# A hybrid decoder step with 32 experts: weight places at multiples of 4096 bytes, transposed shift columns, and the first place refilled in halves

## The chip, the cores and the metric

The kernel runs on one core of one Trainium2 chip. The metric is the device time of one execution in microseconds (us), the median of several runs. A core has TensorE (PE; its weight loads are listed as PEld), VectorE (DVE), ScalarE (ACT), GpSimd (POOL) and SyncE (SP), which here issues nearly all DMAs. All arithmetic is in float32.

## What is computed

One layer for 256 prompt rows and 8 sample rows (264 tokens, width 1024): an adaLN-modulated norm, one wide projection, sliding-window attention beside an RWKV-7 mixer, then a mixture of experts, top 4 of 32:

```python
h  = rms_norm(x, norm1) * (1 + sc1) + sh1
q, k, v, p_rw, g_a, g_b = split(h @ w_in)
x  = x + gt1 * ((sigmoid(g_a) * (attn(q, k, v) @ w_pa) + sigmoid(g_b) * (rwkv7(p_rw) @ w_pb)) @ w_o)
h2 = rms_norm(x, norm2) * (1 + sc2) + sh2
logits = h2 @ w_router + b_router;  top_v, top_i = top_k(logits, 4);  gates = softmax(top_v)
for e in range(32):                       # each expert for the tokens that chose it
    u   = h2 @ w1[e] + b1[e]              # 1024 -> 2048
    act = min(u_glu, 7) * sigmoid(1.702 * min(u_glu, 7)) * (clip(u_lin, -7, 7) + 1)
    y  += gate_e * (act @ w2[e] + b2[e])  # 1024 -> 1024
x  = x + gt2 * y
```

One expert has 8 MB of w1 and 4 MB of w2; all 32 are read, 403 MB of the 467 MB that the execution moves.

## The kernel before

**Order of the work.** Up to some 340 us the kernel computes modulation, projections, attention, the RWKV scan, the mixer and the router. Then it gathers, expert by expert, up to 64 token rows (8 sample rows at fixed slots, 56 for prompt tokens), multiplies them by the expert's weights and adds the result back. The order of every engine is written out by hand; engines wait for each other through named semaphores.

**Chunks and places.** An expert's weights come in six chunks of 2 MB: c = 0 to 3 of w1, c = 4 and 5 of w2. On each of the 128 partitions a chunk is one run of 16384 bytes, in HBM as in SBUF. Chunks are counted through, n = 6 x expert + c. There are eight places: 0 to 5 in the tensor `ring` (which also takes the weights of the stages before), 6 and 7 in `arena`. For n = 8 and n = 17 a ninth place in two halves serves (`NINTH`, the end of `arena` and a part of `PH`). The first 24 chunks follow the list `FIRST_PLACES`; from n = 24 on chunk n takes place (n + 6) mod 8, in a loop over j.

Tensors lie in SBUF in the order of the `sb` calls, each rounded up to 32 bytes, and the first starts at byte 16512 = 4 x 4096 + 128 of its partition. So `ring` starts at 16512 and its six places, 16384 bytes apart, all 128 bytes behind a multiple of 4096; `arena` starts at 150528, 3072 bytes behind one.

**Queue of SP.** The loads are issued by SP in order. Chunks 0 to 8 go to places that the stages before have left (lines 412 to 434; place 5 waits for the last of gate2's matmuls). n = 9 to 23 (`first_load`, L421 and L426) and the loop (`load`, L441) wait through `slot_used` until TensorE has used the chunk that had the place: `w1_used` counts w1 chunks, `y2_done` w2 chunks. n = 9 takes place 0 and waits for the first chunk of expert 0; n = 10 waits for its second; n = 13 (place 4) waits for chunk 4 of expert 0; n = 24 (place 6) waits for n = 16, chunk 4 of expert 2.

**TensorE ahead of the first expert.** `gather` (L1481) picks the rows by one-hot matmuls; eight small matmuls (L1514) make the shift columns; `gather_transposed` (L1488); `gate2(11, range(2, KD))` (L1463), the last 48 matmuls of the modulation, after which place 5 is free; then `first_product` (L1554), where one chunk is 16 instructions (each float32 matmul is recorded as two). `second_product` (L1577) multiplies by w2. Row 8 of `XR[:, 2]` holds the prompt's shift, rows 0 to 7 what the sample rows add; the small matmuls multiply nine rows by a 9x9 matrix of an identity and a last row of ones, which adds and transposes at once. ScalarE copies the sample columns (L824) and the prompt's column, broadcast to 56 (L825), into `SHX`; VectorE adds `SHX` to the gathered rows (L2187, `xg_evac`), for which the first product waits.

Of the kernel before, what the change touches and what calls it, by code (L numbers as in the profile page):

```python
# [18 lines left out]
P = 128  # L19
D = 1024  # L20
KD = D // P
NP, NS = 256, 8
T = NP + NS
TILES = [(0, 128), (128, 128), (256, NS)]
HQ, HKV, HD, GQA = 8, 2, 64, 4
# [5 lines left out]
NE, FE, C = 32, 1024, 64  # L31
# [20 lines left out]
K_HH = K_SL + 32  # L52
K_BB = K_HH + HQ
K_S4 = K_BB + NS
K_SH = K_S4 + NE
K_COLS = K_SH + NS + 1


PARAMS = [("b_mod", 48), ("norm1", 8), ("norm2", 8), ("rw_mu", 14), ("rw_w0", 4), ("rw_a0", 4),
# [9 lines left out]
def constants():  # L69

    c = np.zeros((P, K_COLS), np.float32)
    p = np.arange(P)[:, None]
    m = np.arange(P)[None, :]
    c[:, K_ID:K_ID + P] = p == m
    c[:, K_II:K_II + P] = p % 64 == m % 64
    c[:, K_BO:K_BO + P] = p // 64 == m // 64
    c[:, K_ONE:K_ONE + P] = 1.0
    c[:, K_US:K_US + P] = p < m
    s, t = p % 64, np.arange(64)[None, :]
    c[:, K_M2:K_M2 + 64] = t > s  # L80
    c[:, K_M2 + 64:K_M2 + 128] = t >= s
    for i, b in enumerate(LEVELS):
        c[:, K_LV + 64 * i:K_LV + 64 * i + 64] = (t // b % 2 == 1) & (s // b == t // b - 1)
    slot = np.arange(2 * C) % C
    c[:, K_IO:K_IO + 2 * C] = np.where(slot < NS, -1e6, slot + 1)
    c[:, K_IE:K_IE + NE] = np.arange(NE)
    dist = WINDOW - np.arange(KEYS)
    half = NE // 2
    far = half + (np.log(np.maximum(dist, 1).astype(np.float32) / half) / np.log(128 / half) * half).astype(np.int32)
    bucket = np.where(dist < half, dist, np.minimum(far, NE - 1))  # L90
    c[:, K_HM:K_HM + 4] = (p % 2 == np.arange(4) // 2) & (p // 64 == np.arange(4) % 2)
    c[:, K_SL:K_SL + 32] = (p % 8 // 2 == np.arange(32) // 8) & (p // 8 % 8 == np.arange(32) % 8)
    c[:, K_HH:K_HH + HQ] = p % 8 == np.arange(HQ)
    c[:, K_BB:K_BB + NS] = p // 8 == np.arange(NS)
    c[:, K_S4:K_S4 + NE] = p % NE == np.arange(NE)
    c[:NS, K_SH:K_SH + NS] = np.eye(NS)
    c[NS, K_SH:K_SH + NS + 1] = 1.0
    c[:NE, K_OB:K_OB + KEYS] = np.arange(NE)[:, None] == bucket[None, :]
    return c

# [25 lines left out]
def build(nc, io):  # L126
    with ExitStack() as ctx:
        sem = Sems(nc, ctx)

        def sb(name, shape, dt=F32):  # L130
            return ctx.enter_context(nc.sbuf_tensor(name, shape, dt))


        ring = sb("ring", [P, 6, 8, 512])
        RZ = ring[:, RZ_SLOT:6, :, :].rearrange("p a b c -> p (a b c)")
        cst = sb("cst", [P, K_COLS])
        PH = sb("PH", [P, NCH * T + KD * T])
        PT, HTf = PH[:, 0:NCH * T], PH[:, NCH * T:NCH * T + KD * T]
        HT = HTf.rearrange("p (a b) -> p a b", b=T)
        arena = sb("arena", [P, 10 * 1024])  # L140
        SG, BM = arena[:, 0:16 * T], arena[:, 16 * T:16 * T + HQ * 2 * P]
        XM = arena[:, 16 * T + HQ * 2 * P:30 * T + HQ * 2 * P]
        XT = sb("XT", [P, KD, T])
        SQ = sb("SQ", [P, KD, T])
        XR = sb("XR", [P, 3, D])
        modT = sb("modT", [P, 48, 9])
        PC = sb("PC", [P, NPAR])
        b1T = sb("b1T", [P, 4, NE * 4])
        cT = sb("cT", [P, KD, 32])
        A1 = sb("A1", [P, KD, 9])  # L150
        RS = sb("RS", [P, T])
        SS = sb("SS", [P, 14, NS])
        dec = sb("dec", [P, 4, NS])
        brow = sb("brow", [NS * HQ, KEYS])
        sinkb = sb("sinkb", [P, HQ])
        sinkc = sb("sinkc", [NS * HQ, 1])
        tab = sb("tab", [NE, HQ])
        st = sb("st", [P, 82])
        pcol = sb("pcol", [P, 4, NCHUNK])

# [59 lines left out]
        GRB, SHX = [view(cT.rearrange("p a b -> p (a b)"), 0, 4, C), view(RS, 0, 4, C)], cst[:, K_M2:K_M2 + 512]  # L220
# [12 lines left out]
        tabx = view(SG, 0, NS * HQ)  # L233
        Qz = view(PT, NCH * T - 576, 576)
        pTs, PSf, OS = view(XRf, 2048, NS * HQ), view(XRf, 2112, NS * HQ)[0:NS], view(XRf, 2176, NS, HQ)
        epsc = sb("epsc", [P, 4])
        qk_eps, gn_eps, warm = epsc[:, 0:1], epsc[:, 1:2], epsc[0:1, 3:4]
        kvr = view(XRf, 10 * T, 2, P)
        MR, ML = RS[:, 0:P], RS[:, 0:2 * P]
# [4 lines left out]
        ps = ctx.enter_context(nc.psum_tensor("ps", [P, 8, 512], F32))  # L244
        ID = cst[:, K_ID:K_ID + P]
# [41 lines left out]
        def expert_chunk(e, c):  # L287
            return w1v[e, c] if c < 4 else w2v[e, c - 4]

        def slot_tile(slot, c):  # L290

            x = ring[:, slot, :, :].rearrange("p a b -> p (a b)") if slot < 6 else arena[:, (slot - 6) * 8 * 512:(slot - 5) * 8 * 512]
            return x.rearrange("p (k n) -> p k n", n=D if c in (4, 5) else 2 * FE)
# [9 lines left out]
        FIRST_PLACES = [n if n < 9 else n - 9 if n < 17 else 8 if n == 17 else n - 18 for n in range(24)]  # L303
# [15 lines left out]
        def slot_used(c, i):  # L319

            return (sem["w1_used"], 4 * i + c + 1) if c < 4 else (sem["y2_done"], 2 * i + c - 3)
# [43 lines left out]
        def _(sp):  # L365
# [7 lines left out]
            for g, (kind, src, j) in enumerate(stream):  # L373
                slot = slots_of[g]
# [65 lines left out]
                sp.wait_ge(*slot_used(back % 6, first + back // 6))  # L440
                sp.dma_start(slot_tile(slot, c), expert_chunk(e + h, c)).then_inc(sem[f"ring{slot}"], 16)  # L441

            for n in range(9, 24):
                m = user_before(n)
                sp.wait_ge(*slot_used(m % 6, m // 6))
                first_load(n)
# [133 lines left out]
        def _(act):  # L580
            chain = Chain(act, sem["act_chain"])
# [239 lines left out]
            act.wait_ge(sem["pos_done"], 2)  # L821
            shift = SHX.rearrange("p (b c) -> p b c", c=C)
            columns = ps[:, 1, 0:16 * KD].rearrange("p (b c) -> p b c", c=16)
            act.copy(shift[:, :, 0:NS], columns[:, :, 0:NS])  # L824
            act.copy(shift[:, :, NS:C], columns[:, :, NS:NS + 1].broadcast_to([P, KD, CP])).then_inc(sem["sqrt_done"], 1)  # L825

            act.wait_ge(sem["a_done"], a_end("mod11"))
# [42 lines left out]
        def _(pe):  # L870
# [640 lines left out]
            pe.wait_ge(sem["h2s_ready"], 1)  # L1511
            for b in range(KD):
                lo = b % 2 * 512 + b // 2 * P
                last = mm(ps[:, 1, 16 * b:16 * b + NS + 1], XR[0:NS + 1, 2, lo:lo + P], cst[0:NS + 1, K_SH:K_SH + NS + 1],  # L1514
                          start=True, stop=True)
            last.then_inc(sem["pos_done"], 1)
            pe.wait_ge(sem["xr_evac"], 1)
            gather_transposed()
# [15 lines left out]
            def landed(j, h, c):  # L1534

                if j is None:
                    slot, turns = first_place(6 * h + c)
                    count = 16 * (before[slot] + turns + 1) if slot < 8 else 32 * (turns + 1)
                else:
                    slot, turns = place(h, c)  # L1540
                    count = j * 48 + 16 * (before[slot] + FIRST_PLACES.count(slot) - 3 + turns + 1)
                return slot, count

            def first_product(j, h, ahead):

                for c in range(4):
                    slot, count = landed(j, h, c)
                    if c in ahead:
                        ahead[c]()
                    pe.wait_ge(sem[f"ring{slot}"], count)  # L1550
                    for k in (2 * c, 2 * c + 1):
                        for hh in range(2):
                            for lin in range(2):
                                last = mm(ps[64 * lin:64 * lin + 64, 2 + hh, :], XG[:, k % 4, k // 4, :],  # L1554
                                          slot_row(slot, c, k % 2, lin * FE + hh * 512),
                                          start=(k == 0), stop=(k == KD - 1))
                    last.then_inc(sem["w1_used"], 1)

            def hidden_transposed(i, hh):
# [171 lines left out]
        def _(dve):  # L1731
# [450 lines left out]
            chain(v.tensor_scalar(st[:, 81:82], st[:, 81:82], 1.0, None, ALU.subtract))  # L2182
            done(v.tensor_copy(rounds_i[:, 1:2], st[:, 81:82]), "rounds_ready", 1)

            dve.wait_ge(sem["sqrt_done"], 3)
            dve.wait_ge(sem["xg_done"], 1)
            v.tensor_tensor(XGf, ps[:, 5, :], SHX, ALU.add).then_inc(sem["xg_evac"], 1)  # L2187
            dve.wait_ge(sem["act_part"], 1)
# [75 lines left out]
            def bias_tables():  # L2264

                dve.wait_ge(sem["rows_moved"], 32)
                for s in range(2):
                    at = slice(64 * s + 32, 64 * s + 64)
                    last = v.tensor_tensor(B2G[at, :], B2R[at, :], G2[at, :], ALU.mult)
                last.then_inc(sem["rows_used"], 1)  # L2270
                dve.wait_ge(sem["rows_done"], 1)
                for s in range(2):
                    at = slice(64 * s + 32, 64 * s + 64)
                    last = v.tensor_copy(GB[at, 0:T], ps[at, 1, 0:T])
                last.then_inc(sem["rows_used"], 1)

            def sample_bias():

                dve.wait_ge(sem["rows_done"], 2)
                for s in range(2):  # L2280
                    at = slice(64 * s, 64 * s + NS)
                    last = v.tensor_tensor(YL[at, :], ps[at, 1, :], G2[at, :], ALU.mult)
                done(last, "rows_used", 3)
                for s in range(2):
                    at = slice(64 * s, 64 * s + NS)
                    v.tensor_tensor(SACC[at, :], YL[at, :], SACC[at, :], ALU.add)

            def sample_x():

                dve.wait_ge(sem["rows_done"], 3)  # L2290
                for s in range(2):
                    at = slice(64 * s, 64 * s + NS)
                    last = v.tensor_tensor(SACC[at, :], ps[at, 1, :], SACC[at, :], ALU.add)
                last.then_inc(sem["rows_used"], 1)
# [94 lines left out]
```

## Time and profile before

| | us |
|---|---|
| runs shown | 1274.0, 1273.28, 1273.55; median 1273.55 |
| profiled execution, its time | 1274.96 |
| its span, first to last instruction | 1273.1 |
| TensorE busy | 1199.9 (94%) |
| VectorE, ScalarE, GpSimd busy | 489.9, 265.6, 54.2 |

The span is what the trace covers; the profiled execution's own time is 1.86 us longer. Lines with an engine, an operation and `out<-in` name tensors of the program; L1554 is line 1554. SPq is SP issuing a DMA. "x16" is a number of instructions. PEclk is the clock that TensorE was granted, as a share of 2.4 GHz.

### The profile page before, as it was taken

How to read it: one execution, taken by the hardware profiler on the slowest of the kernel's cores; microseconds unless marked ns; L12 is line 12 of the kernel's file. 1: busy time of each engine (PE TensorE's matmuls, PEld its weight loads, DVE VectorE, ACT ScalarE, POOL GpSimd, SP SyncE). 2: the span in 40 equal slices, each digit the busy share in tenths (PEclk: the TensorE clock that was granted, in tenths of full speed). 3: DMA queues.
4: the chain of work that ended last, by engine and by line, in shares of the span. 5: the costliest groups of instructions: out<-in, count | busy, mean ns of one | idle time of the engine just before them, and what ended most of it. 6: DMA issues, size and time to landing. Idle time of an engine off the chain costs nothing.

```text
span 1273.1 us, 20304 instructions
## 1 busy us (share of the span) xinstructions
PE 1199.9 (94%) x8065; PEld 577.7 (45%) x8065; DVE 489.9 (38%) x1066; ACT 265.6 (21%) x496; POOL 54.2 (4%) x69
## 2 busy tenths in 40 slices
PE   7999999999999999999999999999999999999997
PEld 5887778788743333333333333333333333333333
DVE  3155756564433224432223333232232233333433
ACT  2013651120321112211112112111111112121110
POOL 0010624000000000000000000000000000000000
PEclk9999999999999999999999999999999999999999
DMA  9976332377699999999999999999999999999996
GB/s 359 370 275 249 115 105 70 102 253 312 250 389 424 412 427 429 430 429 430 428 431 430 430 430 429 430 430 429 430 430 429 430 430 430 429 429 429 429 430 257
DMA packets 57762, 467.23 MB, mean 367 GB/s; under 512 B 5229, under 2 KB 8561, under 8 KB 32602
## 3 DMA queue, kind: packets, MB, share of 16 engines
q1 hardware_dynamic: 55498, 461.08, 87.2%
q0 software_dynamic: 1664, 5.20, 1.5%
q8 instruction: 44, 0.72, 0.2%
q10 hardware_dynamic: 544, 0.13, 0.0%
q14 instruction: 12, 0.10, 0.0%
HBM read 463.91 MB, written 5.09 MB: 368 GB/s over the span
## 4 chain that ended last, share of the span: by engine, by line
PE 63%; DMA 30%; DVE 4%; ACT 2%; issue 1%; SPq 0%; DVEq 0%; POOL 0%
DMA ring<-in_w 29%; PE ps L1554 20%; PE ps L1577 11%; PE ps L970 5%; PE ps L1481 3%; PE ps L1504 3%; PE ps L1429 2%; PE ps L1397 2%; PE ps L960 2%; PE ps L1563 2%; PE ps L978 1%; PE ps L1488 1%; ACT PH L845 1%; PE ps L939 1%; PE ps L1280 1%
## 5 line engine op out<-in xcount | busy, mean ns | idle before, releaser
L1554 PE MATMUL ps<-ring,PH 128*64 128x512 f32 x1472 | 328.6, 596 | 26.5 <-DMA ring<-in_w 26.5
L2223 DVE TENSOR_TENSOR SQ<-ps,SQ 128x512 f32<-128x512 f32 x124 | 77.0, 684 | 415.1 <-PE ps L1504 414.9
L1554 PEld LDWEIGHTS ps<-ring,PH 128*64 128x64 f32 x1472 | 103.6, 137 | 243.6 <-issue 188.4
L1577 PE MATMUL ps<-ring,PH 128*64 128x512 f32 x736 | 163.0, 596 | 0.0
L840 ACT COPY PH<-ps 128x512 f32<-128x512 f32 x62 | 33.3, 589 | 579.6 <-PE ps L1554 579.6
L1554 PE MATMUL ps<-arena,PH 128*64 128x512 f32 x504 | 112.2, 594 | 7.6 <-DMA arena<-in_w 7.6
L1577 PEld LDWEIGHTS ps<-ring,PH 128*64 128x64 f32 x736 | 50.9, 137 | 95.7 <-issue 95.7
L1554 PEld LDWEIGHTS ps<-arena,PH 128*64 128x64 f32 x504 | 35.5, 137 | 82.2 <-issue 66.1
L970 PE MATMUL ps<-PH,ring 128*128 128x264 f32 x304 | 69.3, 388 | 0.2 <-issue 0.2
L2216 DVE TENSOR_TENSOR PH<-ps,XR 128x512 f32<-128x512 f32 x31 | 21.5, 692 | 108.2 <-PE ps L1577 108.2
L970 PEld LDWEIGHTS ps<-PH,ring 128*128 128x128 f32 x304 | 57.5, 190 | 10.6 <-issue 1.1
L1481 PE MATMUL ps<-XR,PH 128*64 128x512 f32 x256 | 62.0, 605 | 0.2 <-DVE PH L2164 0.2
L1504 PE MATMUL ps<-PH 64*128 64x512 f32 x248 | 61.6, 615 | 0.0
L1577 PE MATMUL ps<-arena,PH 128*64 128x512 f32 x248 | 55.0, 596 | 0.0
L960 PE MATMUL ps<-PH,ring 128*128 128x264 f32 x208 | 54.8, 404 | 0.1
L960 PEld LDWEIGHTS ps<-PH,ring 128*128 128x128 f32 x208 | 37.3, 191 | 7.9 <-issue 1.4
L840 ACT ACT_TABLE_LOAD x31 | 39.8, 1283 | 0.9 <-issue 0.4
L843 ACT ACT_TABLE_LOAD x31 | 39.8, 1283 | 0.5
L1504 PEld LDWEIGHTS ps<-PH 64*128 64x128 f32 x248 | 21.3, 185 | 39.8 <-issue 39.8
L1563 PEld LDWEIGHTS ps<-cst,PH 128*128 128x128 f32 x256 | 27.4, 140 | 25.9 <-ACT PH L840 24.3
L577 POOL TENSOR_TENSOR SQ<-PH,SQ 128x256 f32<-128x256 f32 x2 | 1.4, 717 | 829.2 <-ACT PH L865 829.2
L1563 PE MATMUL ps<-cst,PH 128*128 128x128 f32 x256 | 35.3, 280 | 0.7 <-ACT PH L840 0.7
(485 smaller groups left out, 1176.6 us busy)
## 6 DMA issues: line engine op xcount, KB each, us to landing
ring<-in_w SPq DMA_DIRECT2D x144, 2048.0 KB, 31.8
arena<-in_w SPq DMA_DIRECT2D x46, 2048.0 KB, 31.7
ring<-in_w_mod SPq DMA_DIRECT2D x12, 2048.0 KB, 15.2
ring<-in_w_in SPq DMA_DIRECT2D x8, 2048.0 KB, 11.8
ring<-in_w_o SPq DMA_DIRECT2D x2, 2048.0 KB, 11.1
ring<-in_w_in SPq DMA_DIRECT2D x2, 1024.0 KB, 18.1
ring<-in_w_pa SPq DMA_DIRECT2D x1, 2048.0 KB, 8.9
ring<-in_w_pb SPq DMA_DIRECT2D x1, 2048.0 KB, 9.2
```

The lines of the kernel that those rows point to most:

```text
L840: act.copy(UR[:, h, :].rearrange("p (f r) -> p f r", f=4), ps[:, 2 + h, :].rearrange("p (r f) -> p f r", f=4)).then_inc(sem["ur_evac"], 1)
L843: act.activation(US_, UG, ACT.Sigmoid, scale=1.702).then_inc(sem["us_ready"], 1)
L960: last = mm(ps[:, GATE_BANK[b], 0:T], w[:, k, s * P:s * P + P], HT[:, k, :], start=(k == 0), stop=(k == KD - 1))
L970: last = mm(bank[:, 0:T], w[:, k, s * P:s * P + P], HT[:, k, :], start=(k == 0), stop=(k == KD - 1))
L1397: last = mm(ps[:, k % 4, 0:T], w[:, i, k * P:k * P + P], (OA, OT)[q][:, i, :], start=(i == 0), stop=(i == 3))
L1429: last = mm(ps[:, 4 + k % 2, 0:T], w[:, i, (k % 4) * P:(k % 4) * P + P], HT[:, i, :], start=(i == 0), stop=(i == KD - 1))
L1481: last = mm(ps[64 * s:64 * s + 64, 0, :], OH[:, n, :], XR[:, n, s * 512:s * 512 + 512], start=(n == 0), stop=(n == 1))
L1504: last = mm(ps[:, banks[m][s], :], GT[64 * s:64 * s + 64, m * P:m * P + P], YS[64 * s:64 * s + 64, :], start=start, stop=True)
L1554: last = mm(ps[64 * lin:64 * lin + 64, 2 + hh, :], XG[:, k % 4, k // 4, :], slot_row(slot, c, k % 2, lin * FE + hh * 512), start=(k == 0), ...
L1563: last = tr(ps[:, 2 + hh, f * P:f * P + P], UR[:, hh, f * P:f * P + P], ID)
L1577: last = mm(ps[64 * hh:64 * hh + 64, 4, :], AC[:, f, :], slot_row(slot, c, f % 4, hh * 512), start=(f == 0), stop=(f == NF - 1))
L2223: v.tensor_tensor(acc, ps[:, banks[p // 2][p % 2], :], acc, ALU.add).then_inc(sem["comb_used"], 1)
```

## The change

- Five small tensors (`b1T`, `modT`, `dec`, `tab`, `epsc`; 3968 bytes together) are now laid ahead of `ring`, and `arena` right behind it. `ring` starts at byte 20480 = 5 x 4096, `arena` at 118784 = 29 x 4096, so that all eight places start at multiples of 4096.
- The eight small matmuls become eight transposes against the identity. The nine columns of constants go. ScalarE no longer copies the sample columns; VectorE adds the prompt's shift to them.
- n = 9 is loaded in two DMAs of 1 MB each. The first waits only for the first half of chunk 0 (k = 0, a new count of `rows_done`), the second for all of it. The counts on place 0's semaphore and on `rows_done` move accordingly.

```diff
-K_SH = K_S4 + NE
-K_COLS = K_SH + NS + 1
+K_COLS = K_S4 + NE
...
-    c[:NS, K_SH:K_SH + NS] = np.eye(NS)
-    c[NS, K_SH:K_SH + NS + 1] = 1.0
...
+        b1T = sb("b1T", [P, 4, NE * 4])
+        modT = sb("modT", [P, 48, 9])
+        dec = sb("dec", [P, 4, NS])
+        tab = sb("tab", [NE, HQ])
+        epsc = sb("epsc", [P, 4])
         ring = sb("ring", [P, 6, 8, 512])
+        arena = sb("arena", [P, 10 * 1024])
         RZ = ring[:, RZ_SLOT:6, :, :].rearrange("p a b c -> p (a b c)")
         cst = sb("cst", [P, K_COLS])
         PH = sb("PH", [P, NCH * T + KD * T])
...
-        arena = sb("arena", [P, 10 * 1024])
...
-            for n in range(9, 24):
+            for k in range(2):
+                sp.wait_ge(*((sem["rows_done"], 1) if k == 0 else slot_used(0, 0)))
+                sp.dma_start(slot_tile(0, 3)[:, k:k + 1, :], expert_chunk(1, 3)[:, k:k + 1, :]).then_inc(sem["ring0"], 16)
+            for n in range(10, 24):
...
-            act.copy(shift[:, :, 0:NS], columns[:, :, 0:NS])
             act.copy(shift[:, :, NS:C], columns[:, :, NS:NS + 1].broadcast_to([P, KD, CP])).then_inc(sem["sqrt_done"], 1)
...
-                last = mm(ps[:, 1, 16 * b:16 * b + NS + 1], XR[0:NS + 1, 2, lo:lo + P], cst[0:NS + 1, K_SH:K_SH + NS + 1],
-                          start=True, stop=True)
+                last = tr(ps[:, 1, 16 * b:16 * b + NS + 1], XR[0:NS + 1, 2, lo:lo + P], ID[0:NS + 1, 0:NS + 1])
...
+                    if slot == 0 and turns:
+                        count += 16
...
-                    count = j * 48 + 16 * (before[slot] + FIRST_PLACES.count(slot) - 3 + turns + 1)
+                    count = j * 48 + 16 * (before[slot] + FIRST_PLACES.count(slot) - 3 + turns + 1) + (16 if slot == 0 else 0)
...
+                        if j is None and (h, k) == (0, 0):
+                            last.then_inc(sem["rows_done"], 1)
...
             dve.wait_ge(sem["sqrt_done"], 3)
+            chain(v.tensor_tensor(shift[:, :, 0:NS], columns[:, :, 0:NS], shift[:, :, NS:2 * NS], ALU.add))
             dve.wait_ge(sem["xg_done"], 1)
```

The three waits of VectorE on `rows_done` become 2, 3 and 4 for 1, 2 and 3.

## Rows read from the trace of the kernel before

**Rows 1.** The page: span, then DMA share and GB/s in 40 equal slices.

```profile
span 1273.1 us, 20304 instructions
...
DMA  9976332377699999999999999999999999999996
GB/s 359 370 275 249 115 105 70 102 253 312 250 389 424 412 427 429 430 429 430 428 431 430 430 430 429 430 430 429 430 430 429 430 430 430 429 429 429 429 430 257
```

**Rows 2.** Busy time by stretch: length, engines (x instructions), PEclk, DMA share, GB/s.

```profile
700.00:800.00 100.00, 92.90 (x438) 32.49 (x440) 36.79 (x86) 19.38 (x30) 0.00 (x0) 1.00 1.01 430
```

**Rows 3.** The chain that ended last: start, duration, what.

```profile
450.40 1.92 PE ps L1504 x8
...
477.31 1.92 PE ps L1504 x8
...
1251.71 2.80 PE ps L1679 x12
```

**Rows 4.** Timeline of TensorE: start, duration, matmuls, in brackets the wait before.

```profile
723.63 3.65 PE L1554 MATMUL ps<-arena,PH 128*64 128x512 f32 x16 [1.20 <-DMA arena<-in_w]
...
748.10 3.65 PE L1554 MATMUL ps<-ring,PH 128*64 128x512 f32 x16 [0.78 <-DMA ring<-in_w]
752.99 3.65 PE L1554 MATMUL ps<-ring,PH 128*64 128x512 f32 x16 [1.24 <-DMA ring<-in_w]
...
840.74 3.65 PE L1554 MATMUL ps<-arena,PH 128*64 128x512 f32 x16 [1.19 <-DMA arena<-in_w]
...
870.09 3.65 PE L1554 MATMUL ps<-ring,PH 128*64 128x512 f32 x16 [1.23 <-DMA ring<-in_w]
```

**Rows 5.** Timeline of SP's queue: n = 13 and 14, n = 24 and 25.

```profile
379.47 3.76 SPq L421 DMA_DIRECT2D ring<-in_w  x2
...
433.45 3.74 SPq L441 DMA_DIRECT2D arena<-in_w  x2
```

**Rows 6.** Busy time by stretch around both releases (columns as in rows 2).

```profile
380.00:383.00 3.00, 3.00 (x16) 1.01 (x14) 0.09 (x1) 0.00 (x0) 0.00 (x0) 1.00 0.93 347
...
425.00:434.00 9.00, 8.68 (x46) 3.52 (x46) 7.73 (x18) 3.88 (x6) 0.00 (x0) 1.00 1.01 431
434.00:437.00 3.00, 3.00 (x18) 1.00 (x16) 0.28 (x1) 0.00 (x0) 0.02 (x1) 1.00 0.85 333
```

**Rows 7.** Timeline of all engines from the gather to the first product.

```profile
346.54 0.23 DVE L2157 SCALAR_TENSOR_TENSOR PH<-ps,PH 128x64 f32<-128x64 f32 x1 [0.88 <-PE ps L1474]
...
349.11 1.95 PE L1514 MATMUL ps<-cst,XR 9*128 9x9 f32 x16
...
351.20 0.54 ACT L825 COPY cst<-ps 128x448 f32<-128x448 f32 x1
351.57 2.29 PE L1463 MATMUL ps<-ring,cT 128*32 128x128 f32 x48
351.83 0.69 DVE L2187 TENSOR_TENSOR PH<-ps,cst 128x512 f32<-128x512 f32 x1 [2.39 <-ACT cst L825]
...
353.79 4.51 PE L1554 MATMUL ps<-ring,PH 128*64 128x512 f32 x16
...
358.94 7.09 PE L1554 MATMUL ps<-ring,PH 128*64 128x512 f32 x32
```

**Rows 8.** Timeline of TensorE: the transposes of the same shape at the start.

```profile
6.02 0.99 PE L892 MATMUL ps<-cst,arena 9*128 9x9 f32 x8 [6.02 <-DVE arena L1745]
```

**Rows 9.** Busy time microsecond by microsecond; the third last column is PEclk.

```profile
347.00:348.00 1.00, 0.84 (x8) 0.40 (x6) 0.96 (x4) 0.00 (x0) 0.00 (x0) 1.00 1.00 426
...
350.00:351.00 1.00, 1.00 (x11) 0.98 (x10) 0.00 (x0) 0.00 (x0) 0.00 (x0) 1.00 1.01 434
...
353.00:354.00 1.00, 1.00 (x19) 0.61 (x12) 0.86 (x4) 0.04 (x1) 1.00 (x2) 0.50 0.64 262
...
355.00:356.00 1.00, 1.00 (x6) 0.15 (x4) 0.62 (x5) 0.00 (x0) 0.00 (x0) 0.72 0.92 197
```

**Rows 10.** The chain, in the first stage: 64 modulation matmuls of L1463's shape.

```profile
46.48 1.89 PE ps L939 x64
```

More of the change, by code:

```diff
@@ L145, in build @@
         XR = sb("XR", [P, 3, D])
-        modT = sb("modT", [P, 48, 9])
         PC = sb("PC", [P, NPAR])
-        b1T = sb("b1T", [P, 4, NE * 4])
         cT = sb("cT", [P, KD, 32])
@@ L152, in build @@
         SS = sb("SS", [P, 14, NS])
-        dec = sb("dec", [P, 4, NS])
         brow = sb("brow", [NS * HQ, KEYS])
@@ L156, in build @@
         sinkc = sb("sinkc", [NS * HQ, 1])
-        tab = sb("tab", [NE, HQ])
         st = sb("st", [P, 82])
@@ L235, in build @@
         pTs, PSf, OS = view(XRf, 2048, NS * HQ), view(XRf, 2112, NS * HQ)[0:NS], view(XRf, 2176, NS, HQ)
-        epsc = sb("epsc", [P, 4])
         qk_eps, gn_eps, warm = epsc[:, 0:1], epsc[:, 1:2], epsc[0:1, 3:4]
@@ L2183, in _ @@
             done(v.tensor_copy(rounds_i[:, 1:2], st[:, 81:82]), "rounds_ready", 1)
+            shift = SHX.rearrange("p (b c) -> p b c", c=C)
+            columns = ps[:, 1, 0:16 * KD].rearrange("p (b c) -> p b c", c=16)
             dve.wait_ge(sem["sqrt_done"], 3)
+            chain(v.tensor_tensor(shift[:, :, 0:NS], columns[:, :, 0:NS], shift[:, :, NS:2 * NS], ALU.add))
             dve.wait_ge(sem["xg_done"], 1)
@@ L2270, in bias_tables @@
                 last.then_inc(sem["rows_used"], 1)
-                dve.wait_ge(sem["rows_done"], 1)
+                dve.wait_ge(sem["rows_done"], 2)
                 for s in range(2):
@@ L2277, in sample_bias @@
             def sample_bias():
-                dve.wait_ge(sem["rows_done"], 2)
+                dve.wait_ge(sem["rows_done"], 3)
                 for s in range(2):
@@ L2288, in sample_x @@
             def sample_x():
-                dve.wait_ge(sem["rows_done"], 3)
+                dve.wait_ge(sem["rows_done"], 4)
                 for s in range(2):
```

## The prediction, made before the changed kernel ran

> **What bounds the kernel now.** I read the page first, then the busy time by stretch, then the chain of waits, and last single instructions around the routing stage and the start of the stream of expert weights. On the page the reader is to see where the DMA line turns to 9 in every slice: from the thirteenth slice on, some 382 us, the core moves 412 to 431 GB/s and hardly anything else changes until the last slice [rows 1]. In a stretch of this stream TensorE still has pauses, 92.90 us busy in 100, while the DMA share is 1.01 [rows 2]. The chain says the same from the other side: where TensorE does not wait, one expert takes 477.31 - 450.40 = 26.91 us [rows 3]; the transfers for one expert take more, as the next view shows. So the stream of weights sets the end, and TensorE has about 2.3 us of slack in each expert.
>
> The pace of the stream is read from the starts of those matmuls that had waited for a transfer [rows 4]. From 723.63 to 752.99 and from 840.74 to 870.09 lie six transfers each, all into ring places: 58.71 / 12 = 4.893 us for one. From 752.99 to 840.74 lie three times six, each with four ring places and two arena places: 87.75 / 3 = 29.25, and (29.25 - 4 x 4.893) / 2 = 4.839 us for one into the arena. The two kinds differ by 0.054 us in every round, although size and source are alike. They differ in where they start: ring places 128 bytes, arena places 3072 bytes behind a multiple of 4096.
>
> What sets the stream's start? Its transfers wait for TensorE to give places back. Before n = 24 (first chunk of the fifth expert) the DMA engines are saturated, 1.01 and 431 GB/s; then there is a hole, 0.85 and 333 GB/s [rows 6], because SP could issue n = 24 only at 433.45, when the place was given back [rows 5]. The same happens on a smaller scale at n = 13: issued at 379.47 [rows 5], hole from 380 to 383 [rows 6]. From 353.79 to there TensorE runs experts without waiting for data. So the end is: TensorE's progress until the release for n = 24, then a saturated stream, then the tail. The last transfer that TensorE waits for is n = 189 (1251.71 [rows 3]); behind it it works on without a wait.
>
> **The change part by part.** *All places at multiples of 4096.* No row shows a transfer to such a start. Bounds: the ring's 4.893 us (nothing changes) and below it the arena's 4.839; that it comes out lower still is not excluded, and I allow half the step between the two, 0.027 us, as an end. I take the arena's value: an arena start is already a multiple of 1024, the nearer row to the new starts. From n = 24 to n = 189 there are 166 transfers, 42 to the arena (two in eight, from the first) and 124 to the ring: 124 x 0.054 = 6.7 us. What a faster transfer gains before n = 24 is worth nothing: the hole there only grows. After it nothing new gets in the way, since TensorE's 26.91 us stay below six transfers of 4.84, 29.0.
>
> The step between ring and arena has a counterpart in the Trainium skill, DMA: Bandwidth & Descriptors, section How a descriptor splits into AXI transactions: a descriptor that does not start on a multiple of 256 bytes takes a further transaction, and the unused bytes of the first still cost time. By its counting a 16384-byte run that starts 128 bytes off takes 516 beats for 512, 0.78%; the rows show 0.054 of 4.839, 1.1%. By the rule as an estimate the gain would be 124 x 0.038 = 4.7 us, and the sum below 2.0 us smaller; by the rows it is 6.7. The trace decides.
>
> *Shift columns as transposes.* Eight matmuls, recorded as 16 instructions, with their LDWEIGHTS, took 1.95 us from 349.11 on [rows 7]. The same shape as a transpose stands at the kernel's start: eight in 0.99 us, eight instructions [rows 8]. So 1.95 - 0.99 = 0.96 us are saved on TensorE. Bounds: half the count at the same pitch gives 0.94; a transpose without gain gives 0. I take 0.95. It lies on TensorE's straight path: behind it come L1488, gate2's 48 matmuls and the first chunk, whose waits end early enough. ScalarE's small copy (L824) is dropped; VectorE gets an add of 128x64 in its place, ahead of L2187. Now L825 runs 351.20 to 351.74 and L2187 351.83 to 352.52 [rows 7]. With the columns 0.95 us earlier and 0.2 us of copy saved, L825 ends at about 350.6; the add (0.23 us, as L2157 of the same 128x64 out of PSUM) brings L2187's end to about 351.7. TensorE wants it at 353.79 - 0.95 = 352.8, or at 352.0 in the case below. Cost nothing, margin 0.3 us; beyond that each microsecond late is one on the path.
>
> *A consequence for the clock.* The granted clock was 1.00 up to 351, 0.50 in 353 to 354, and 0.72 in 355 to 356, where it comes back [rows 9]: 1.2 GHz instead of 2.4. The fall follows the 1.95 us of 9-column matmuls. It costs: gate2's 48 matmuls took 2.22 us (351.57 to 353.79), while 64 of that form take 1.89 at full clock [rows 10], so 48 take 1.41; the first chunk took 4.44 instead of half of 7.02, 3.51 ([rows 7], each less the 0.07 that a last matmul runs on). Together 0.81 + 0.93 = 1.74 us. The change halves the small matmuls. Ends: the fall stays (0), or it goes (1.74 gained). The nearest row is 347 to 348, a microsecond with 0.84 us busy after another group of small matmuls (346 to 347 us), where the clock kept 1.00 [rows 9]; the new stretch of about 0.95 us is nearer to that. I take 1.74, without much confidence.
>
> *First place in two halves.* n = 9 goes out in two DMAs of 1 MB, the first after half of the first chunk, some 1.8 us sooner; n = 10 and the rest wait as before. SP issues one more DMA (0.33 us), nothing is queued behind it in time. Worth nothing: the next hole, n = 13, is set by TensorE's second product, which no edit here speeds by itself, and the hole at n = 24 swallows what is left. If that cover were gone, it would be worth up to half a chunk, 1.8 us.
>
> *The rest.* The constants are nine columns shorter, counts on one semaphore move by one, the first loads go to aligned places too: TensorE waits for none of them until 353, so nothing.
>
> **Sum.** 6.7 + 0.95 + 1.74 = 9.4 us. The profiled execution has a span of 1273.1 and a time of 1274.96, so 1.86 around the span; this gives a span of 1263.7 and a time of 1265.6. The median of the three runs is 1273.55, 1.41 below the profiled one: 1264.2 for a median.
>
> **The rivals.** *The clock falls all the same.* For: L1488 and the rest of the small work stay. The sum is then 6.7 + 0.95 = 7.65, 1265.9.
>
> *Less than the arena's pace.* A start may matter in another grain than the one in which the arena's differs from the ring's. At half the step the stream gives 124 x 0.027 = 3.3 us, and with 2.69 at the head the time is 1267.5. For: nothing measured at such starts. Against: the arena starts in the coarser grain already. By the counting of the Trainium skill's section on AXI transactions, the transfer would be 4.855 us and the time 1266.2, an estimate.
>
> *The start is not what slows the ring.* Every ring place starts 128 off, and every arena place is also in another region, read by TensorE at other times; the trace cannot separate the two. Then the stream keeps its pace and 0.95 to 2.69 us are left: 1272.6 to 1270.9. Against: the ring's places have one pace, though the first and the last lie 81920 bytes apart: the five transfers from 723.63 to 748.10 took 4.894 us each, the sixth, into the last place, 4.89 [rows 4]. The Trainium skill, SBUF — State Buffer, section Who interferes with whom, has DMA on ports of its own, never in conflict with a compute engine, which speaks against this rival; no row here shows that by itself.
>
> *Slower.* Transfers to starts that all agree in their low 12 bits could be slower than today's. The mean of the 166 transfers is now (124 x 4.893 + 42 x 4.839) / 166 = 4.879. With 2.69 us won at the head, the kernel is slower by 0.2% (2.55 us) once a transfer takes 4.879 + 5.24 / 166 = 4.911 us. One more step as between arena and ring, 4.947, would give 166 x 0.068 - 2.7 = +8.6 us, 1282.1. Nothing in the trace speaks for it, but no row has such a start.
>
> **How the numbers follow.** Forecast 0.38, clock falls all the same 0.31, less than the arena's pace 0.10, start without effect 0.13, slower transfers 0.05; 0.03 for what I have not seen. Predicted 1264.2. For the range: upward the clock case with half the step, 1265.9 + 3.3 = 1269.2, so 1269.0; downward 166 x 0.027 = 4.5 below the forecast would be 1259.7, for which nothing speaks but that it is not excluded, and I stop at 1261.5. That leaves out the last two cases, 0.18, and little else. A change under 0.2%, 2.5 us, cannot be told from none here. The first three cases and half of the fourth (1270.9, the clock without its fall) are faster: 0.86; the rest of the fourth and some of the unseen 0.08; slower 0.06.
>
> The ceiling that the Trainium skill states (DMA: Bandwidth & Descriptors, Where 436 GB/s comes from), 435.2 GB/s, would be 4.819 us for one transfer, an estimate: 3.3 us below the forecast at most. The arena's 4.839 us, 433 GB/s, is 0.4% short of it.
>
> **What the next profile would show.** Right: matmuls that waited for six transfers in a row start 29.0 to 29.1 us apart whatever the place; GB/s of 433 to 434; the transposes as eight instructions in about 1 us; a clock of 1.00 through the first chunk; n = 24 issued about 2.7 us before 433.45 and still behind a hole; n = 9 early with no trace of it at n = 24. Wrong: ring and arena still apart, or both above 4.89; a fall of the clock near the first chunk; no hole at n = 24, which would mean that the early loads counted after all.

## The result, and the profile after

The changed kernel took 1269.72 us (median of ten runs, 1267.67 to 1275.3) against 1274.58 for the kernel before (ten runs): ratio 0.9967, 95% interval 0.9954 to 0.998. That is 4.2 us faster (2.5 to 5.9), on the side that was forecast, but far from the 9.4 us, and the time lies above the end of the range, 1269.0. On another chip the same two kernels gave 0.9974 (0.9961 to 0.9986), 3.3 us. The profiled execution, 1267.67 us, is the fastest of the ten; its span is 7.3 us shorter than that of [rows 1], which is more than the medians differ by.

The page after, span, DMA share and GB/s as in [rows 1]:

```profile
span 1265.8 us, 20297 instructions
...
DMA  9976331367699999999999999999999999999996
GB/s 366 383 256 249 114 114 70 103 240 307 245 428 428 420 430 430 430 431 431 431 432 431 431 431 432 431 433 431 432 431 431 431 432 431 431 432 430 430 430 267
```

The plateau moved from mostly 429 to 430 up to 430 to 433 GB/s. Stretches as in [rows 2, 6], those of 3 us behind the releases of n = 13 and n = 24:

```profile
376.50:379.50 3.00, 3.00 (x16) 1.00 (x14) 0.11 (x1) 0.00 (x0) 0.00 (x0) 1.00 1.01 401
...
432.00:435.00 3.00, 3.00 (x16) 1.01 (x14) 1.41 (x4) 0.00 (x0) 1.04 (x2) 1.00 1.01 404
700.00:800.00 100.00, 93.59 (x440) 31.98 (x436) 32.63 (x77) 17.93 (x27) 0.00 (x0) 1.00 1.01 431
```

n = 13 is issued at 375.95 here, 3.5 us earlier than in [rows 5], so its hole lies that much earlier. Both holes are shallower: 401 GB/s for 347 at n = 13, 404 for 333 at n = 24 (399 from 430.5 to 433.5, as far behind the issue as in [rows 6]). In 700 to 800 TensorE is 0.7 us busier than before, which fits a stream that feeds it a little faster.

The pace is best read from the chain that ended last. There each wait of TensorE for a transfer is one piece, and from one such piece to the next but one expert there are 12 transfers. Before (start, duration, what), the first and the last of seven in a row:

```profile
718.24 34.71 DMA ring<-in_w
...
1069.58 34.70 DMA ring<-in_w
```

and after:

```profile
713.26 34.43 DMA ring<-in_w
...
1063.36 34.43 DMA ring<-in_w
```

From first to last lie six times 12 = 72 transfers: 351.34 / 72 = 4.880 us for one before, 350.10 / 72 = 4.8625 after. The forecast had 4.879 and 4.839. TensorE's waits, as in [rows 4], show no step between ring and arena any more; six transfers take 29.13 to 29.22 (forecast: 29.0 to 29.1):

```profile
718.53 3.65 PE L1554 MATMUL ps<-arena,PH 128*64 128x512 f32 x16 [1.19 <-DMA arena<-in_w]
...
742.85 3.65 PE L1554 MATMUL ps<-ring,PH 128*64 128x512 f32 x16 [0.62 <-DMA ring<-in_w]
747.74 3.65 PE L1554 MATMUL ps<-ring,PH 128*64 128x512 f32 x16 [1.24 <-DMA ring<-in_w]
...
772.04 3.65 PE L1554 MATMUL ps<-ring,PH 128*64 128x512 f32 x16 [0.61 <-DMA ring<-in_w]
776.88 3.65 PE L1554 MATMUL ps<-ring,PH 128*64 128x512 f32 x16 [1.19 <-DMA ring<-in_w]
...
835.23 3.65 PE L1554 MATMUL ps<-arena,PH 128*64 128x512 f32 x16 [1.19 <-DMA arena<-in_w]
```

The head, as in [rows 7]:

```profile
346.24 1.94 PE L1480 MATMUL ps<-XR,PH 128*64 128x512 f32 x8 [0.16 <-DVE PH L2166]
...
348.11 0.66 PE L1513 MATMUL ps<-cst,XR 9*128 9x9 f32 x8
...
348.86 0.66 PE L1487 MATMUL ps<-cst,PH 128*128 128x128 f32 x4
...
349.44 0.23 DVE L2190 TENSOR_TENSOR cst<-ps,cst 128x64 f32<-128x64 f32 x1 [1.01 <-ACT cst L824]
...
349.70 0.69 DVE L2192 TENSOR_TENSOR PH<-ps,cst 128x512 f32<-128x512 f32 x1
...
351.12 3.65 PE L1554 MATMUL ps<-ring,PH 128*64 128x512 f32 x16 [0.16 <-issue]
...
353.09 2.04 SPq L442 DMA_DIRECT2D ring<-in_w  x2
...
429.90 3.76 SPq L438 DMA_DIRECT2D arena<-in_w  x2
```

The transposes are eight instructions in 0.66 us, and the next group starts 0.75 us behind their start; in the kernel before it started 1.87 us behind the start of the 16 instructions (349.11 to 350.98). VectorE ends the sum at 350.39, 0.7 us ahead of the first product, which takes 3.65 us where it took 4.51. Both halves of the first place are issued from 353.09 on, and n = 24 at 429.90, 3.55 us before the time in [rows 5] (2.7 were forecast; 1.0 of it is a gather that started earlier, 346.24 for 347.24, which no edit is known to cause).

### The profile page after: what moved, and what is told of

It is laid out like the page before. It is cut to its first block, busy times and chain, and to the rows that moved or that the text cites. A ratio compares the mean times of both kernels' runs of the same rounds, so it can differ in the third digit from the quotient of the medians.

```text
span 1265.8 us, 20297 instructions
## 1 busy us (share of the span) xinstructions
PE 1194.8 (94%) x8057; PEld 573.7 (45%) x8057; DVE 490.2 (39%) x1067; ACT 265.5 (21%) x495; POOL 54.2 (4%) x69
## 4 chain that ended last, share of the span: by engine, by line
PE 68%; DMA 25%; DVE 4%; ACT 2%; issue 1%; SPq 0%; DVEq 0%; POOL 0%
DMA ring<-in_w 24%; PE ps L1554 22%; PE ps L1579 12%; PE ps L969 5%; PE ps L1480 3%; PE ps L1503 3%; PE ps L1428 2%; PE ps L1396 2%; PE ps L959 2%; PE ps L1565 2%; PE ps L977 1%; PE ps L1487 1%; PE ps L1681 1%; ACT PH L844 1%; PE ps L938 1%
```

## The experiments

All ratios are to the kernel before on the same chip; chains are read as above, over 72 transfers.

**1. Alignment alone** (before, with this order of tensors):

```
+        b1T = sb("b1T", [P, 4, NE * 4])
+        modT = sb("modT", [P, 48, 9])
+        dec = sb("dec", [P, 4, NS])
+        tab = sb("tab", [NE, HQ])
+        epsc = sb("epsc", [P, 4])
         ring = sb("ring", [P, 6, 8, 512])
+        arena = sb("arena", [P, 10 * 1024])
```

(the same six lines go from their old places).

> The kernel before with the tensor order of the changed one alone: all eight places at multiples of 4096; shift columns, ScalarE's copy and the first place as before. Theory A (the start of a transfer matters, but by about 0.024 us where I had put 0.054, since the arena's true pace is some 4.862 and the ring's some 4.886): eight transfers in a row land in 38.90 us instead of 39.04, the median is 2.5 to 3 us below the kernel before, ratio about 0.998; n = 24 is issued about as before (433 to 434 us). Theory B (the order is not what made the stream faster; the head gave it all): eight transfers stay at 39.04, ratio 1.000.

Measured: 0.9978 (0.9964 to 0.9992); 719.15 to 1069.24, 350.09 us: 4.862 for one, 38.90 for eight. Theory A: the order of the tensors alone makes the stream faster, and the time falls by 2.8 us (0.9 to 4.6).

**2. No alignment** (the changed kernel with the diff of experiment 1 taken back).

> The changed kernel with the tensor order of the kernel before: transposes and halves stay, ring places are 128 bytes off again. Theory A: eight transfers land in 39.04 us; the head is 1.1 us shorter from the transposes and up to 3.5 more where the falls of the clock are absent in the run, so the median is 1 to 2.5 us below the kernel before, ratio 0.998 to 0.999. Theory B: eight transfers land in 38.90 us as in the changed kernel, ratio about 0.997.

Measured: 1.0003 (0.9992 to 1.0014), and slower transfers than in the kernel before:

```profile
717.57 34.89 DMA ring<-in_w
...
1070.17 34.84 DMA ring<-in_w
```

352.60 / 72 = 4.897, 39.18 for eight. Neither theory had this. The constants, which lie ahead of the arena in the old order, are nine columns narrower in the changed kernel. Rounded to 32 bytes they take 6112 bytes a partition instead of 6144, so the arena begins 3040 instead of 3072 bytes behind a multiple of 4096. Experiment 5 puts them back.

**3. and 4. A pad of 128 or 256 bytes ahead of ring and arena** (the changed kernel):

```
+ pad = sb("pad", [P, 32])     # 64 in experiment 4
  ring = sb("ring", [P, 6, 8, 512])
```

> The changed kernel with a pad of 128 bytes ahead of the ring: all eight places, the arena's two among them, start 128 bytes behind a multiple of 4096. Theory A: all eight are as slow as the ring was, eight in 39.09 us (39.0 to 39.1), packets into the arena jitter as those into the ring did; the median is 3 to 4 us above the changed kernel, ratio to the kernel before about 1.000 less the head's 1 to 2.5 us, 0.998 to 0.9995. Rival (it is the region, not the start): the arena's two keep their pace and the ring's too, eight in 38.90 us, ratio 0.997.

> The changed kernel with a pad of 256 bytes ahead of the ring: all eight places start 256 bytes behind a multiple of 4096. Theory A with a grain of 256 bytes or less: nothing is lost, eight transfers in 38.90 us, ratio to the kernel before 0.997 as for the changed kernel. Rival (the grain is coarser, up to 4096): eight transfers in 39.0 us or more, ratio 0.998 to 0.9995.

Measured: with 128 bytes 1.0015 (1.0002 to 1.0027), with 256 bytes 0.9963 (0.995 to 0.9975). The chains, 128 first:

```profile
713.39 34.82 DMA ring<-in_w
...
1065.78 34.82 DMA ring<-in_w
```

```profile
712.71 34.44 DMA ring<-in_w
...
1062.80 34.44 DMA ring<-in_w
```

352.39 / 72 = 4.894, and 350.09 / 72 = 4.862. It is the start and not the region: with all eight places 128 bytes off, eight transfers take 39.15, more than the 39.04 of the kernel before, whose arena is not off. And a multiple of 256 does as well as one of 4096.

**5. No alignment, constants as wide as before** (`K_COLS = K_S4 + NE + NS + 1`, nine unused).

> As the second experiment, but with the constants as many columns wide as before (nine unused ones behind), so that the arena is again 3072 bytes behind a multiple of 4096, as in the kernel before, and not 32 or 64 bytes less. Theory A (a start on a multiple of 256 is fast, any other slow): eight transfers land in 39.04 us, not in the 39.18 of the second experiment, ratio to the kernel before 0.998 to 0.9995. Theory B (the second experiment's slower stream came from the halves or from the transposes): 39.18 again, ratio about 1.000.

Measured: 0.9991 (0.9974 to 1.0007); 719.25 to 1070.60, 351.35 us, 4.880, as in the kernel before. So 32 bytes of some other tensor had cost experiment 2 its arena.

**6. No transposes** (the changed kernel, with ScalarE's copy back and VectorE's add out as well):

```
-                last = tr(ps[:, 1, 16 * b:16 * b + NS + 1], XR[0:NS + 1, 2, lo:lo + P], ID[0:NS + 1, 0:NS + 1])
+                last = mm(ps[:, 1, 16 * b:16 * b + NS + 1], XR[0:NS + 1, 2, lo:lo + P], cst[0:NS + 1, K_SH:K_SH + NS + 1],
+                          start=True, stop=True)
```

> The changed kernel with the shift columns as matmuls again (and ScalarE's copy, without VectorE's add); places aligned, first place in halves. Theory A: the stream is that of the changed kernel, 38.90 us for eight transfers; the path ahead of the first product is 1.1 us longer, and the start of the stream of n = 24 with it; ratio about 0.9975 against 0.9967 of the changed kernel, which is near what can be told. My record's claim that the clock falls behind the matmuls: first chunk 4.4 us long; rival (the falls come at times of their own): first chunk 3.65 as in the changed kernel.

Measured: 0.9975 (0.9961 to 0.999), not separable from the changed kernel. This trace has the fall of the clock: the second of these pieces is the shift columns, the last one the first chunk.

```profile
346.41 1.94 PE ps L1484 x8
348.34 1.88 PE ps L1517 x16
...
353.08 4.39 PE ps L1559 x16
```

**7. and 8. n = 24 and 25 issued early; the same with n = 9 whole** (in 8 also `for n in range(9, 24)` in place of the halves):

```
+ for n in (24, 25):
+     sp.wait_ge(*slot_used((n - 9) % 6, (n - 9) // 6))
+     sp.dma_start(slot_tile(n - 18, n % 6), expert_chunk(4, n % 6)).then_inc(sem[f"ring{n - 18}"], 16)
- with sp.Fori(1, NE // 4) as j:
-     for n in range(24):
+ with sp.Fori(1, NE // 4 - 1) as j:
+     for n in range(2, 26):
          load(j * 4, j * 4, n // 6, n % 6)
+ for n in range(2, 24):
+     load(NE - 4, NE - 4, n // 6, n % 6)
```

> The changed kernel with the loads n = 24 and 25 taken out of the loop: they wait for the place's own last users, n = 15 and 16, where the loop's count makes them wait for n = 16 and 17. Theory A (the hole at n = 24 is that wait, and the head and the early loads are worth nothing only because it swallows them): the gap between the landings of n = 23 and 24 is 4.86 us instead of 6.26, no hole at 432 us, and the time is 1.4 us below the changed kernel, ratio to the kernel before about 0.9955. Rival (the next release, n = 26's, is late too, or the SP program that grows by a loop body brings holes of its own): the hole moves to n = 26 or into the loop's end, time as the changed kernel, ratio 0.9967.

> The seventh experiment's kernel with the first place loaded whole again, after the first chunk. Theory A (the halves are hidden by the transfers of n = 4 and 5, in flight until 360.6 us, while n = 9 whole could go out at 355): landings from n = 10 on as in the seventh experiment, time equal to within 0.5 us. Rival (the halves were hidden only by the hole at n = 24): 1 to 1.8 us slower than the seventh experiment, ratio 0.9965 to 0.997.

Measured: 0.9969 (0.9953 to 0.9985) and 0.9953 (0.9936 to 0.9971). In experiment 7 the load goes out 9.6 us earlier and the hole is gone (SP's queue, then the stretch as above):

```profile
420.34 10.06 SPq L449 DMA_DIRECT2D arena<-in_w  x2
...
432.00:435.00 3.00, 3.00 (x16) 1.00 (x14) 1.40 (x4) 0.00 (x0) 1.05 (x2) 1.00 1.02 437
```

In the median nothing is won or lost that can be told: the intervals are some 2 us wide to each side. Of the longer gap between two landings that I had read as a hole of 1.4 us only 3 x (437 - 404) / 437 = 0.2 us was one; the gap between the landings of n = 23 (416.92 + 17.4) and n = 24 (420.34 + 20.0) is still 6.0 us in experiment 7, not the expected 4.86.

The traces show a little more than the medians. From the start of the first product to the end of the wait that ends between 1096 and 1104 us, with a first chunk of 3.65 us each time, it takes 746.3 to 746.7 us with halves (changed kernel, 14, 4) and 746.9 and 747.1 with the first place whole (12, 1); with n = 24 early 745.5 with halves (7) and 746.1 and 746.2 without (8, 15). By these few traces the halves bring about 0.5 us and the early n = 24 about 0.9.

**9. Tail with less work** (y_prompt lacks x and the output bias; `added=True` of both calls goes as well):

```
-                for n in range(2):
-                    for s in range(2):
-                        for p in range(4):
-                            mm(ps[:, COMBINE_BANKS[n][s], p * P:p * P + P], XT[:, 4 * s + p, n * P:n * P + P], ID,
-                               start=(p == 0), stop=False, is_transpose=True)
...
-                        mm(ps[:, COMBINE_BANKS[n][s], :], GB[64 * s + 32:64 * s + 64, n * P:n * P + P], B2G[64 * s + 32:64 * s + 64, :],
-                           start=True, stop=False)
```

> The changed kernel without two pieces of the work that the experts 28 to 30 carry beside their own (numbered from 0): the 16 transposes that add x to the output and the 8 matmuls that add the output bias (1.90 and 1.92 us of TensorE); y_prompt then lacks x and the bias. Theory A (TensorE sets the last 107 us, and is late against the stream by about 1 us at the end): TensorE waits for transfers again after 1151 us, and the time behind the landing of n = 189 falls from 22.1 us to about 21; ratio to the kernel before 0.996, against 0.9967 for the changed kernel, near what can be told. Rival (the stream sets the end still, as my record had it): no change behind the landing of n = 189.

Measured: 0.9948 (0.9927 to 0.9968), not separable from the changed kernel. In the changed kernel's first trace the chain has no wait for a transfer after the one that begins at 1118.26. Here it has two more:

```profile
1148.94 34.58 DMA arena<-in_w
...
1207.42 34.66 DMA ring<-in_w
```

But the changed kernel's second trace (experiment 14) waits for n = 189 too:

```profile
1213.92 33.17 DMA ring<-in_w
```

and its end, 1268.9, lies 21.8 us behind that landing (1247.09), as far as in experiment 9 (1263.9 - 1242.08); the first trace has 22.1, and 21 was expected. So 3.8 us less work moved the end by nothing beyond what two traces of one kernel differ by. TensorE and the stream run nearly level there, and which of them ends last changes from execution to execution.

**10. to 12. Falls of the clock:** the small matmuls of experiment 6 done twice (`for b in (*range(KD), *range(KD))`), the kernel before again, experiment 1 again.

> The changed kernel with the shift columns as matmuls again, and each of them done twice (32 instructions in a row instead of 16, same result). My record's theory (the clock falls behind a stretch of small matmuls): with 3.8 us of them it falls for certain right behind, the first chunk takes 4.4 us. Rival (the falls come for reasons that the shift columns don't set): as likely as not no fall there, the first chunk takes 3.65 us.

> The kernel before, unchanged, for a second trace of it. My record's theory: the granted clock falls at about 352 us again and the first chunk takes 4.4 us. Rival (falls differ from execution to execution): falls at other places than in the first trace, none or others in the routing stage.

> The first experiment's kernel for a second trace, to see whether the routing stage with matmuls again has no fall behind them. My record's theory: a fall, first chunk 4.4 us, and the first trace was the exception. Rival: falls differ from execution to execution.

Measured, one execution each (1272.75, 1275.57, 1268.36 us): a fall in 10 (first chunk 4.17 us), none behind the shift columns in 11 and 12. The kernel before, second trace, same program as in [rows 7]:

```profile
350.58 1.94 PE ps L1481 x8
352.52 1.88 PE ps L1514 x16
...
354.98 1.45 PE ps L1463 x48
356.43 0.17 issue
356.59 3.65 PE ps L1554 x16
```

These two traces of one program give the price of the fall: gate2's 48 matmuls and the first chunk took 2.22 + 4.44 = 6.66 us with it (the prediction's readings of [rows 7]) and 1.45 + 0.17 + 3.65 = 5.27 without it, 1.4 us less.

**13., 16. and 17. Some places off.** In the changed kernel, pads of 128 bytes: between ring and arena (13: two of eight places off), between the ring's second and third place and again ahead of the arena (16: four off), the first of these alone (17: six off, other ones than before). In 16 the arena, behind two pads, starts 256 bytes behind a multiple of 4096. The diff of 16; 17 is without pad2, and 13 keeps the ring whole:

```
-        ring = sb("ring", [P, 6, 8, 512])
+        low = sb("low", [P, 2, 8, 512])
+        pad = sb("pad", [P, 32])
+        high = sb("high", [P, 4, 8, 512])
+        pad2 = sb("pad2", [P, 32])
```

> The changed kernel with a pad of 128 bytes between ring and arena: the ring's six places stay at multiples of 4096, the arena's two start 128 bytes behind one, the opposite mix of the kernel before. Theory A (a start off 256 costs a transfer 0.032 us, as uniform streams show, and steps between landings in a mix overstate it): eight transfers in 38.95 us (38.94 to 38.97), while the landings into the arena come 0.04 to 0.06 us further apart than those into the ring; ratio to the kernel before 0.997 to 0.998. My record's reading (the step between landings is the price, 0.054): eight in 39.01 us. Rival (the arena's start doesn't matter, only the ring's): 38.90 us.

> The changed kernel with a pad of 128 bytes between the ring's second and third place, and another one ahead of the arena: places 3 to 6 of the ring start 128 bytes off, the first two and the arena's two at multiples of 4096; four of eight off. Second limit (no eight transfers in less than 38.90; otherwise 8 x 4.839 + 0.054 for each place off, from the landings of the kernel before): 38.71 + 4 x 0.054 = 38.93 us. Straight line from two to six off (38.90 to 39.04): 38.97. If all of the ring's places off cost alike and the arena nothing, from 38.90 for none to 39.04 for six: 38.99.

> The changed kernel with one pad of 128 bytes between the ring's second and third place: the first two at multiples of 4096, the other four and the arena's two 128 bytes off; six of eight off, as in the kernel before, but with the ring's first two as the aligned ones in place of the arena's. Second limit, by number alone: 38.71 + 6 x 0.054 = 39.04 us, as the kernel before. If the arena's start doesn't matter: 38.93 to 38.99, as for four.

Measured: 0.9972 (0.9959 to 0.9986), 0.9973 (0.9959 to 0.9987), 0.9991 (0.9979 to 1.0003). The chains of 13, 16 and 17 (in 16 and 17 the ring is two tensors, low and high):

```profile
714.14 34.43 DMA ring<-in_w
...
1064.22 34.43 DMA ring<-in_w
```

```profile
714.56 34.60 DMA high<-in_w
...
1064.95 34.58 DMA high<-in_w
```

```profile
715.66 34.70 DMA high<-in_w
...
1067.02 34.71 DMA high<-in_w
```

350.08, 350.39 and 351.36 us; for eight transfers (a ninth of it):

| places off by 128 | measured | 38.71 + 0.054 for each, not under 38.90 |
|---|---|---|
| 0 (changed kernel; 4) | 38.90 | 38.90 |
| 2 (13) | 38.90 | 38.90 |
| 4 (16) | 38.93 | 38.93 |
| 6 (17) | 39.04 | 39.04 |
| 8 (3) | 39.15 | 39.14 |

What I expected of 13 fell: in this stretch two places off cost nothing, not 0.05. Only the rival's number, 38.90, came out, but its reason, that the arena's start doesn't matter, does not fit experiment 3, and 17 speaks against it again. That led to the rule of the last column, written down before 16 and 17 ran: each start off costs the 0.054 us that [rows 4] show, but no eight transfers take less than 38.90, whatever their starts. 16 and 17 came out at its figures, and not at those of the other readings. The kernel before has other distances (its arena is 3072 off, a multiple of 256), counts as six off, and has 39.04.

The rule holds for the steady stretch of the chains, from 713 to 1067 us. It is not shown for the stream's first part: measured from the first product's start as in experiments 7 and 8, the trace of 13 takes 747.8 us and that of 16 748.4, some 1.3 and 1.9 us more than with no place off (746.3 to 746.7), where the rule gives 0 and some 0.6. It is one trace each, and the cause is open.

**14. and 15. The changed kernel and experiment 8 again.**

> The changed kernel once more, on the chip of the run before and behind it. Theory A (alignment 2.9 to 3.2 us, transposes 1.1, the fall of the clock behind the shift columns about half of 1.74 on average): 4.0 to 5.2 us below the kernel before, ratio 0.996 to 0.997. My record's sum: 9.4 us, ratio 0.9926.

> The eighth experiment's kernel once more, beside the changed one. Theory A (the hole at n = 24 is worth no more than 0.3 us in the changed kernel and the halves are worth nothing): the same as the changed kernel, ratio to the kernel before 0.996 to 0.997. Rival (the 0.9953 of its first run is real): 1.5 to 2 us below the changed kernel, ratio 0.995.

Measured: 0.9974 (0.9961 to 0.9986) and 0.9966 (0.9949 to 0.9983): the same. No version measurably beats the changed kernel; experiment 4, whose pad keeps the starts on multiples of 256, equals it.

## Why the prediction was wrong

**The step that failed: the stream's pace, 6.7 us forecast, 2.9 measured.** The prediction took the arena's 4.839 us for all eight places and said that "after it nothing new gets in the way". Something does: a stream whose places all start well goes no faster than 4.8625 us a transfer, 431.3 GB/s. With 124 ring transfers in 166 off, the mean of [rows 4], 4.88, was only 0.0175 above that: 166 x 0.0175 = 2.9 us, and alignment alone (experiment 1) took 2.8 us off the time. The price of a bad start, 0.054, is what each further one costs from four off to eight; what was not seen is that a single row of 4.839 between slow neighbours is no pace that a whole stream can hold. Single steps of 4.84 stand in the changed kernel too, into the ring as well (772.04 to 776.88), beside steps of 4.89 (742.85 to 747.74), though all its places start alike. The trace of before could not have named the limit, but a bound was there: I had counted a stop at 4.839 as the near end and something faster as the far one, and a stop between 4.839 and 4.88 only for another reason. That reason, the grain, was wrong: 256 bytes do (experiment 4), and the arena was already on it. What the second limit is stays open; experiments 13 and 16 show only that it doesn't depend on these starts.

The Trainium skill's rule (DMA: Bandwidth & Descriptors, How a descriptor splits into AXI transactions) holds in its grain: 128 bytes off is slow, 256 off is not, and 3040 off is slower than 3072 (experiments 2 to 5). By its counting the loss is 0.78%, an estimate; all eight off against none is 352.39 / 350.10, 0.65%, which includes the limit that hides part of it. The gain that the prediction worked out by the rule, 4.7 us, an estimate, lies nearer to the 2.9 than the 6.7 does.

**The clock, 1.74 us forecast, some 0.7 in a median.** The whole fall costs 1.4 us (experiment 11 against [rows 7]); the forecast had put gate2 at full clock at 1.41 and the first chunk at 3.51, where they take 1.62, wait included, and 3.65. The fall at the first product is absent in the changed kernel, as forecast. But it isn't always there in the kernel before: of six traces with the shift columns as matmuls three show a first chunk of 4.2 to 4.4 us (before, 6, 10) and three 3.65 (1, 11, 12); of thirteen with transposes none shows it. So the edit seems to take it away, and in a median that is worth about half of 1.4, an estimate from these counts. Whether the matmuls cause it is not settled: twice as many brought it too, in one execution.

**Transposes, 0.95 forecast:** 1.87 - 0.75 = 1.1 us on TensorE's path in these traces. In time they can't be told from nothing (experiment 6 against the changed kernel). VectorE's add was covered, as forecast.

**Halves, nothing forecast:** nothing that the times can tell (8, 15), about 0.5 us in the traces. The reason given, that the hole at n = 24 swallows what they win, does not hold in them: the halves are ahead by about as much with the hole as with it filled (0.5 and 0.7 us), and not by the 1.8 us that were named for the case without it.

**The end:** In the changed kernel's first trace TensorE's last wait for a transfer ends at 1151.2 (1118.26 + 32.97), not at n = 189, so by this trace the count of 166 was some 19 too high; that is at most 19 x 0.0175 = 0.3 us. In its second trace the last wait is that for n = 189, as forecast.

**The sum again:** 2.9 + 1.1 + 0.7 = 4.7 us, for 4.2 (2.5 to 5.9) and 3.3 (1.8 to 5.0) measured. The pair of profiled executions shows 7.3. By the end of the first chunk (358.30 and 354.77) it has 3.5 of them: 1.1 from the transposes, the whole 1.4 of the fall, and 1.0 because the gather of the first expert starts earlier. That start differs from execution to execution by more than this: it is 346.24 and, in the second trace of the changed kernel,

```profile
348.41 1.95 PE ps L1480 x8
```

and 347.24 and 350.58 in the two of the kernel before. Of the rivals, "less than the arena's pace" came nearest for the stream, 3.3 us for 2.9, with the wrong cause; its 1267.5 still counted the whole of the clock. "The start is not what slows the ring", 1270.9 at best, is nearer to the time by luck: experiments 1 to 4 show that the start is what slows it.

## What to carry to other kernels

A step between two kinds of transfer in a mixed stream gives the price of the slow kind, not the pace that is left when all are fast; before the step is multiplied by the count, ask what else could hold the stream just below it, and put that into the range as a case of its own. Put large places on multiples of 256 bytes, and look again when a tensor ahead of them changes its width by a few columns. An effect seen in one execution of the profile (a fall of the clock) counts at full size only if a second trace of the same kernel has it.

## What the runs showed of the hardware

The stream's time is not additive in its starts: in the steady stretch two places of eight off by 128 bytes cost 0.00 us, the next two 0.03, the next two 0.11, the last two 0.11 for eight transfers (38.90, 38.93, 39.04, 39.15). A place 3040 bytes behind a multiple of 4096 is slow, one 3072 behind isn't (with six others 128 off: 4.897 and 4.880 us for a transfer). The mean granted clock of the changed kernel was 0.996 in one trace and 0.991 in the other, with spans of 1265.8 and 1268.9 us:

```profile
core 0: 1265.8 us, clock 0.996
```

```profile
core 0: 1268.9 us, clock 0.991
```
